# Down projection of a feed-forward block: seven products for eight over 24 of its 32 inner tiles

**Profiler page.** One profiled execution on the slowest core, in us unless ns is written; L12 is line 12 of the kernel. 1 busy time (PEld: TensorE's weight loads), 2 busy tenths in 40 slices (PEclk: granted clock), 3 DMA queues, 4 the chain that ended last, 5 costly groups with the idle time before them and its releaser, 6 DMA issues. The chain is left out here.

```text
span 2500.0 us, 29594 instructions
## 1 busy us (share of the span) xinstructions
PE 2421.5 (97%) x11540; PEld 1995.7 (80%) x11540; DVE 1515.9 (61%) x1395; ACT 821.0 (33%) x965; POOL 1246.4 (50%) x687
## 2 busy tenths in 40 slices
PE   7999999899999999999999999999999999999998
PEld 6888888677778888878877778888888878888776
DVE  4986998326765666652435886767767643222575
ACT  5234443455412332330014533333333411000432
POOL 2336887545444545523353265656555533333663
PEclk9999999999999999999999999999999999999999
DMA  6222234687666666653232122222222343112432
GB/s 232 86 92 93 101 110 152 207 302 270 211 208 186 196 195 214 193 172 131 101 135 101 51 85 101 76 76 87 81 84 84 120 167 112 61 63 85 137 109 100
DMA packets 264805, 335.31 MB, mean 134 GB/s; under 512 B 44461, under 2 KB 217850, under 8 KB 259578
## 3 DMA queue, kind: packets, MB, share of 16 engines
q1 hardware_dynamic: 230954, 271.42, 32.5%
q10 hardware_dynamic: 33744, 62.40, 6.8%
HBM read 230.50 MB, written 103.28 MB: 134 GB/s over the span
## 5 line engine op out<-in xcount | busy, mean ns | idle before, releaser
L498 PE MATMUL ps<-act_hi,w_hi 128*128 128x512 f32 x1328 | 534.1, 402 | 9.3 <-DVE act_lo L2761 3.5
L502 PE MATMUL ps<-act_hi,w_lo 128*128 128x512 f32 x1328 | 518.5, 390 | 0.0
L501 PE MATMUL ps<-act_lo,w_hi 128*128 128x512 f32 x1328 | 517.9, 390 | 0.0
L483 POOL TENSOR_SCALAR w_hi<-w_raw 128x1024 fp32r<-128x1024 f32 x123 | 141.6, 1152 | 746.5 <-issue 676.0
L485 POOL TENSOR_TENSOR w_lo<-w_raw,w_hi 128x1024 fp32r<-128x1024 f32 x123 | 332.2, 2701 | 10.3
L498 PEld LDWEIGHTS ps<-act_hi,w_hi 128*128 128x128 f32 x1328 | 250.3, 188 | 66.7 <-issue 7.2
L501 PEld LDWEIGHTS ps<-act_lo,w_hi 128*128 128x128 f32 x1328 | 250.4, 189 | 53.1 <-issue 4.1
L502 PEld LDWEIGHTS ps<-act_hi,w_lo 128*128 128x128 f32 x1328 | 249.7, 188 | 52.8
L2050 POOL TENSOR_TENSOR w_lo<-sm,w_hi 128x512 fp32r<-128x512 f32 x120 | 209.0, 1742 | 115.6 <-ACT w_hi L2404 115.6
L2050 POOL TENSOR_TENSOR w_lo<-w_raw,w_hi 128x512 fp32r<-128x512 f32 x90 | 139.2, 1548 | 151.9 <-ACT w_hi L2404 151.9
L2166 PE MATMUL ps<-t,w_hi 128*128 128x512 f32 x480 | 186.9, 389 | 0.2 <-POOL w_lo L2050 0.2
(11 more groups left out here) (394 smaller groups left out, 5054.0 us busy)
## 6 DMA issues: line engine op xcount, KB each, us to landing
w_raw<-in_w_in_dram SPq DMA_DIRECT2D x34, 1024.0 KB, 6.6
spill<-ring_a ACTq DMA_DIRECT2D x36, 512.0 KB, 2.6
w_raw<-in_w_ffn_down_dram SPq DMA_DIRECT2D x18, 1024.0 KB, 4.9
w_raw<-in_w_ffn_up_dram SPq DMA_DIRECT2D x16, 1024.0 KB, 5.2
w_raw<-in_w_ffn_gate_dram SPq DMA_DIRECT2D x16, 1024.0 KB, 5.3
f_cm<-ring SPq DMA_DIRECT2D x32, 512.0 KB, 2.6
spill<-ring_b ACTq DMA_DIRECT2D x31, 512.0 KB, 4.4
qkv_a<-spill SPq DMA_DIRECT2D x7, 1536.0 KB, 7.6
```

Of the source, the lines that this page charges most:

```text
L483: nc.gpsimd.tensor_scalar(hi, raw, 1.0, 0.0, ALU.mult, ALU.add).then_inc(split_done, 1)
L498: first = nc.tensor.matmul(o, wh, mov[0][:, k, c], start=(k == 0), stop=False)
L501: nc.tensor.matmul(o, wh, mov[1][:, k, c], start=False, stop=False)
L502: last = nc.tensor.matmul(o, wl, mov[0][:, k, c], start=False, stop=(k == KD - 1))
```

**Starting point.**

- time before, median of 3 runs: 2496.48 us (2494.87 to 2498.51)
- the profiled execution: its own time / its span: 2501.76 us / 2500.0 us
- busy in the span: PE, DVE, POOL, ACT: 2421.5, 1515.9, 1246.4, 821.0 us (97%, 61%, 50%, 33%)
- mean granted TensorE clock: 0.988 of full speed
- DMA, mean over the span: 134 GB/s

**Reference program.**

```python
h = rms_norm(x, g_ffn_pre[i])
act = jax.nn.gelu(causal_dwconv(h @ w_ffn_gate[i], conv_ffn_w[i]) + conv_ffn_b[i], approximate=True)
f = (act * (h @ w_ffn_up[i])) @ w_ffn_down[i]
x = x + rms_norm(f, g_ffn_post[i])
e = jax.nn.sigmoid(x @ w_ple_gate[i]) * (p[i].astype(x.dtype) @ w_ple_proj[i])
x = x + rms_norm(e, g_ple_post[i])
```

**Modification.** The first four inner tiles stay as eight plain output tiles, the last four as they were. The 24 between become six blocks of four tiles (512 rows deep). A block has two groups of output channels; in each, the 512x512 weights and the 512x1024 activations are cut into quarters, and seven products of quarters or of sums of quarters (`s1` to `s4` of the weights, `t1` to `t4` of the activations) stand for eight. A product is 12 matmuls into one buffer of two banks. Of the seven, four are added into the output tiles directly and three into sums that are carried over all six blocks (`M1_SUM`, `M6_SUM`, `M7_SUM`) and mixed into the outputs at the end (`products_mixed`). The seven activation operands of a block lie in a ring of eleven places, each of which holds a high and a low part; the raw activations are loaded by quarters.

```diff
+    DN_BLOCKS = 6
+    DN_GROUPS, DN_FIRST = 2 * DN_BLOCKS, 2 * (FFN_GROUPS - 1)
...
+    DN_PRODUCTS = ("a11", "s1", "s2", "a12", "s3", "s4", "a22")
+    DN_HIGH = (0, 1, 3, 2, 4, 5, 6)
+    DN_SUMS = {"t1": (1, 1), "t2": (2, 2), "t3": (4, 3), "t4": (6, 4)}
+    DN_PLACE = (0, 1, 4, 5, 6, 7, 10, 11, 14, 2, 3)
+    M1_SUM, M6_SUM, M7_SUM = (dn_raw[c][:, :, :].rearrange("p a (g t) -> p a g t", g=2) for c in (8, 9, 12))
+    RAW12, RAW22 = (dn_raw[15][:, n, :] for n in range(2))
+    DN_POOL_LOW = (5, 4, 3, 6)
...
+    def dn_in(s, i):
+        name = DN_PRODUCTS[i]
+        return dn_quarter(s, name) if name[0] == "a" else by_gk(sm_d[:, SUM_AT[name][0], :])
+    def dn_quarter(s, name):
+        i, j = int(name[1]) - 1, int(name[2]) - 1
+        raw = w_raw[:, (Q_F1 + s) % 2, :].rearrange("p (j k g i c) -> p j i g k c", j=2, k=2, g=2, i=2)
+        return raw[:, j, i]
...
+    def dn_high(x, i):
+        return dn_op[DN_PLACE[(7 * x + i) % 11]][:, 0, :]
+    def dn_low(x, i):
+        return dn_op[DN_PLACE[(7 * x + i) % 11]][:, 1, :]
+    def dn_sum_of(x, i):
+        return dn_raw[DN_PLACE[(7 * x + i) % 11]][:, 1, :]
+    def dn_from(x, i):
+        return RAW22 if i == 5 else dn_sum_of(x, i)
+    def dn_place_free(eng, x, i):
+        n = 7 * x + i - 11
+        if n >= 0:
+            past(eng, prod_done, dn_count(2 * (n // 7) + 1, n % 7 + 1))
...
+        for name in ("b12", "b11", "b22", "b21"):
+            dn_load(sp, 0, name)
+        dn_group(0)
+        dn_group(1)
+        for name in ("b11", "b12", "b21", "b22"):
+            dn_load(sp, 1, name)
+        for x in range(2, DN_BLOCKS):
+            dn_group(2 * x - 2)
+            for name in ("b12", "b22", "b11"):
+                dn_load(sp, x, name)
+            dn_group(2 * x - 1)
+            dn_load(sp, x, "b21")
...
+        def moving_low(x, i):
+            pool.wait_ge(f_hi_done, 4 + 7 * x + DN_HIGH.index(i) + 1)
+            if i == 3:
+                past(pool, t_summed, 4 * x + 4)
+            nc.gpsimd.tensor_tensor(dn_low(x, i), dn_from(x, i), dn_high(x, i).bitcast(f32), ALU.subtract).then_inc(dn_lowed[0], 1)
+        for i in DN_POOL_LOW:
+            moving_low(0, i)
+        for s in range(DN_GROUPS):
+            for i in range(PRODUCTS):
+                past(pool, w_high, dn_count(s, i + 1))
+                j = PRODUCTS * s + i
+                nc.gpsimd.tensor_tensor(dn_slot(w_lo, j), dn_in(s, i), dn_slot(w_hi, j).bitcast(f32), ALU.subtract).then_inc(w_low[0], 1)
+                if s % 2 and s < DN_GROUPS - 1 and i in (5, 6):
+                    moving_low(s // 2 + 1, {5: 5, 6: 4}[i])
+                if s % 2 == 0 and s and i < 2:
+                    moving_low(s // 2, (3, 6)[i])
...
-        for block in range(D_FULL):
-            for n in range(8):
-                dn_unit(block, n)
...
+        def dn_product(s, i):
+            j, x = PRODUCTS * s + i, s // 2
+            past(pe, w_low, dn_count(s, i + 1))
+            if s % 2 == 0:
+                if i < 3:
+                    pe.wait_ge(f_lo_done, 4 + 3 * x + i + 1)
+                else:
+                    past(pe, dn_lowed, 4 * x + DN_POOL_LOW.index(i) + 1)
+            if j < NBUF:
+                wait_buffer(pe, O_D0, 8 + j)
+            else:
+                past(pe, evicted, dn_count(0, j - NBUF + 1))
+            wh, wl = dn_slot(w_hi, j), dn_slot(w_lo, j)
+            mh, ml = by_two(dn_high(x, i)), by_two(dn_low(x, i))
+            for g in range(2):
+                dst = ps[:, 2 * dn_buf(j) + g, :]
+                for k in range(2):
+                    nc.tensor.matmul(dst, wh[:, g, k, :], mh[:, k, :], start=(k == 0), stop=False)
+                    nc.tensor.matmul(dst, wh[:, g, k, :], ml[:, k, :], start=False, stop=False)
+                    last = nc.tensor.matmul(dst, wl[:, g, k, :], mh[:, k, :], start=False, stop=(k == 1))
+            last.then_inc(prod_done[0], 1)
+        for s in range(DN_GROUPS):
+            for i in range(PRODUCTS):
+                dn_product(s, i)
...
+        f_high(0)
+        past(act, prod_done, PRODUCTS * PAIRS)
+        for i in DN_HIGH:
+            moving_high(0, i)
+        for s in range(DN_GROUPS):
+            for i in range(PRODUCTS):
+                dn_weight_high(s, i)
+                if s % 2 and s < DN_GROUPS - 1 and i < 6:
+                    moving_high(s // 2 + 1, DN_HIGH[i])
+                if s % 2 == 0 and s and i == 0:
+                    moving_high(s // 2, 6)
+                if s == DN_GROUPS - 1 and i == 0:
+                    f_high(1)
...
+        def moving_sum(x, name):
+            n, nth = DN_SUMS[name]
+            past(dve, b12_in, 16 * (x + 1))
+            past(dve, b22_in if name != "t1" else b11_in, 16 * (x + 1))
+            if name == "t4":
+                past(dve, b21_in, 16 * (x + 1))
+            if nth > 1:
+                past(dve, t_summed, 4 * x + (2 if name == "t4" else 1))
+            dn_place_free(dve, x, n)
+            p, q = {"t1": (RAW12, dn_sum_of(x, 0)), "t2": (RAW22, dn_sum_of(x, 1)), "t3": (RAW22, RAW12),
+                    "t4": (dn_sum_of(x, 3), dn_sum_of(x, 2))}[name]
+            v.tensor_tensor(dn_sum_of(x, n), p, q, ALU.subtract).then_inc(t_summed[0], 1)
...
+        def weight_sums(s, names):
+            if s >= DN_GROUPS:
+                return
+            pair_wait(dve, DN_FIRST + s, None)
+            if s:
+                past(dve, w_low, dn_count(s - 1, 6))
+            for name in names:
+                x, y, op = {"s1": (dn_quarter(s, "a21"), dn_quarter(s, "a22"), ALU.add),
+                            "s3": (dn_quarter(s, "a11"), dn_quarter(s, "a21"), ALU.subtract),
+                            "s2": (by_gk(sm_d[:, 0, :]), dn_quarter(s, "a11"), ALU.subtract),
+                            "s4": (dn_quarter(s, "a12"), by_gk(sm_d[:, 1, :]), ALU.subtract)}[name]
+                at, count = SUM_AT[name]
+                if name in ("s2", "s4"):
+                    past(dve, w_sums, dn_count(s, 1 if name == "s2" else 3, 4))
+                v.tensor_tensor(by_gk(sm_d[:, at, :]), x, y, op).then_inc(w_sums[0], 1)
...
+        def dn_evict(s, i):
+            j, a = PRODUCTS * s + i, s % 2
+            past(dve, prod_done, dn_count(s, i + 1))
+            if s < 2 and i == 1:
+                past(dve, dn_mix, a + 1)
+            own = {0: M1_SUM, 2: M6_SUM, 4: M7_SUM}
+            src = ps[:, 2 * dn_buf(j):2 * dn_buf(j) + 2, :]
+            if i in own and s < 2:
+                last = v.tensor_copy(own[i][:, a], src)
             else:
...
+                dst = own[i][:, a] if i in own else dn_out_at(a, *{1: (1, 1), 3: (0, 0), 5: (0, 1), 6: (1, 0)}[i])
+                last = v.tensor_tensor(dst, src, dst, ALU.add)
+            last.then_inc(evicted[0], 1)
+        def products_mixed(a, step):
+            m1, m6, m7 = M1_SUM[:, a], M6_SUM[:, a], M7_SUM[:, a]
+            c11, c12, c21, c22 = (dn_out_at(a, n, h) for n, h in ((0, 0), (0, 1), (1, 0), (1, 1)))
+            out, x, y, need = ((c11, c11, m1, 0), (m1, m1, m6, 1), (c12, c12, c22, 0), (c12, c12, m1, 3), (m6, m1, m7, 2),
+                               (c21, c21, m6, 5), (c22, c22, m6, 5))[step]
+            if step == 0:
+                past(dve, evicted, dn_count(DN_GROUPS - 2 + a, 7))
+            past(dve, dn_mix, 2 + 7 * a + need)
+            v.tensor_tensor(out, x, y, ALU.add).then_inc(dn_mix[0], 1)
...
+        moving_sum(0, "t4")
+        weight_sums(0, ("s1", "s3", "s2", "s4"))
+        dn_out(3)
+        moving_low(0, 0)
+        first_parted(0)
+        moving_low(0, 1)
+        dn_out(4)
+        moving_low(0, 2)
+        dn_out(5)
+        dn_out(6)
+        dn_out(7)
+        first_parted(1)
+        for s in range(DN_GROUPS):
+            x = s // 2
+            for i in range(PRODUCTS):
+                dn_evict(s, i)
+                if i == 2:
+                    weight_sums(s + 1, ("s1", "s3"))
+                if i == 4:
+                    weight_sums(s + 1, ("s2", "s4"))
+                if x + 1 < DN_BLOCKS:
+                    if s % 2 == 0 and i in (3, 5):
+                        moving_sum(x + 1, {3: "t1", 5: "t2"}[i])
+                    if s % 2 and i in (0, 3):
+                        moving_sum(x + 1, {0: "t3", 3: "t4"}[i])
+                    if s % 2 and i in (1, 2, 5):
+                        moving_low(x + 1, {1: 0, 2: 1, 5: 2}[i])
+                elif s % 2:
+                    products_mixed(0, i)
+                    if i in (1, 3, 5, 6):
+                        last_low({1: 0, 3: 1, 5: 2, 6: 3}[i])
+        for step in range(7):
+            products_mixed(1, step)
+        past(dve, dn_mix, 16)
```

More of the change, by code:

```diff
@@ L141, in hybrid_block_kernel @@
     sub_p.close()
+    sub.close()
+    sub = ExitStack()
+    dn_op = [sb(f"dn_op{c}", [P, 2, SEQ], f32r, sub) for c in range(16)]
+    sub.close()
+    sub = ExitStack()
+    dn_raw = [sb(f"dn_raw{c}", [P, 2, SEQ], f32, sub) for c in range(16)]
     sub.close()
@@ L1749, in hybrid_block_kernel @@
```

(197 more changed lines are left out.)

2 lines of the change are left out of this document (removed).

**Forecast.** The prediction took TensorE as the limit: 33 us of matmuls saved, less 12 us of waits in six blocks and 6 us at the end, gives 15 us saved, 2481 us; it predicted 2480 us, range 2464 to 2500.

**Outcome.** About level: a run takes 0.28% more time than it did.

The changed kernel took 2505.14 us (median of 10 runs, 2500.85 to 2509.39) against 2498.10 us beside it: a ratio of 1.0028, 95% interval 1.0019 to 1.0036. The profiled execution has a span of 2505.5 us, 5.5 us more than before. From the first matmul of the down projection to the one after its last it took 364.7 us, before 354.0: 10.7 us more.

The account below looks back on a forecast made before the run.

Parts of the forecast that it names:

- The saving of 33 us: Down projection's middle: 144 matmuls fewer on TensorE's critical path at 0.231 us each, 33 us, if TensorE never waits.
- The first block started without a wait: Start of the middle blocks: filling the first block fits under the 44 us of the opening tiles.
- 2 us of waiting in each of six blocks: Six middle blocks: TensorE waits 2 us in each, 12 us, with VectorE practically full and GpSimd at 35 us.
- three products' lead: Middle blocks: four product buffers and four weight slots hide at most three products, 8 us.
- VectorE's size: Each 38.8 us block: VectorE's evictions, weight sums, activation sums and low parts take 38.2 us, practically full.
- The end: Last group: VectorE's 28 us against 19.4 us of products; closing four tiles wait for the last low part, about 6 us.
- The other side that was named: Blocks and last group: VectorE's long operations at 2.57 us cost 31 + 15 us, 2510 us; chance of slower 0.13.

**Why the prediction was wrong.**

The prediction was 2480 us (2464 to 2500): 33 us of matmuls saved, 12 us lost to waits in six blocks, 6 us at the end. The kernel became slower by 0.28%, to 2505 us. (A block is four inner tiles, 168 matmuls, 38.1 us at TensorE's full pace; six blocks stand between the opening and the closing four tiles.)

- **The main cause.** TensorE saved 144 x 0.227 = 33 us and lost more than that to new waits and to the slow clock behind them. From the first to the last matmul of the stage it took 364.7 us, before 354.0. Beyond its pace of 0.227 us a matmul it lost 48.7 us, of which 30.2 were waits; before it lost 5.3. So 43.4 us were lost against 32.7 saved. The largest part, 31 us, lay at the five boundaries between blocks; 12.1 lay in the closing tiles and 5.7 in the opening ones. At the boundaries VectorE's sum t4 (an activation operand of the next block) came late, ScalarE held the next weight high parts behind t4's operand, and GpSimd had four activation lows of 2.4 to 2.85 us among five weight lows. Moving two of GpSimd's operations and one of ScalarE's, with all the work kept, cut the block from 44.25 to 41.24 us and the kernel to 0.9983 of the one before: order on GpSimd and ScalarE, which were not full (31.4 and 15.2 us busy a block), turned the loss into a small gain. It isn't the only lever: with the old order and VectorE's weight sums cut to a quarter the block was 41.1 us as well, so the late chain is made by VectorE's load and the order together.
- **The saving of 33 us was right.** The products ran at the same pace as the old matmuls, 0.227 us between starts, wherever nothing stopped them. (The forecast's 0.231 holds four matmuls of the norm among the 384 that it was read from; 144 x 0.227 is 32.7 us.) The first block started without a wait, as forecast.
- **The step that failed: "2 us of waiting in each of six blocks".** It took the fill of VectorE and GpSimd (38.2 and 35 of 38.8 us) and let three products' lead hide all but 2 us, 12 us in all. Measured were two waits of 2.0 us at each of five boundaries, which cost 6.1 us each with the restarts and the clock: 31 us. GpSimd was in fact busy only 31.4 us a block, less than forecast, and was still the one that TensorE waited for: it stood idle for others' results and then had its long operations all at once. Moving GpSimd's operations alone gave 1.2 to 1.8 us a block, for ScalarE then held the chain with 9.04 us of waiting for t4; both moves gave 3.0. A sum of busy times can't show this; the order of the queues, which the diff lists, does.
- **The term that was left out: the clock.** At the five boundaries two waits of 2.0 us, 2.6 us of matmuls apart, were each time followed by 3.0 to 3.4 us at the lower of TensorE's two clock levels (1.2 for 2.4 GHz), with matmuls starting every 0.43 us for 0.227: 1.6 us lost a block, 8 in all. With the waits of the blocks filled by idle matmuls the granted clock of the products was 1.00 instead of 0.97 and they took 8 us less. The Trainium skill, "TensorE: Matmul & The Clock Gate", section "What's actually happening", says that an idle TensorE falls back from 2.4 to 1.2 GHz; the trace agrees in the two levels and in that the fall came behind idle time.
- **VectorE's size was too small, by the wrong mean.** 38.2 us a block were forecast and 40.6 of 44.25 measured. Evictions were right (1.21 us). The eight weight sums, 8.8 us in the forecast, took 12.2 in the block read. The low part was taken as 1.76 us, a mean over durations from 1.21 to 3.41 us; it became 2.43. GpSimd's fill alone doesn't set it: with GpSimd's and ScalarE's operations moved GpSimd was busy 33.8 of 41.24 us instead of 31.4 of 44.25, and the low part took 2.13 us. After the better order VectorE is what is left: busy 39.45 of 41.24 us, with 10.4 us of TensorE's waits on one of its low parts. The Trainium skill, "SBUF — State Buffer", section "Who interferes with whom", says that a VectorE instruction with two SBUF inputs contends with a GpSimd instruction that reads SBUF, that this contention is an exclusive lock, and that a VectorE instruction with at most one SBUF input, outside the modes that use two ports, doesn't contend. The trace agrees: the evictions, with one input from PSUM, took 1206 to 1225 ns throughout, and two-input sums of only 128 elements a partition took 277 to 2405 ns.
- **The end: the wait was right (6 forecast, 6.5 measured), its price was not.** The closing tiles took 12.1 us beyond their pace. Of these 1.7 are the four norm matmuls that stood there before too, so the price is 10.4 us: the wait, and 3.9 us of lower clock level and restarts. Making the closing low parts first moved the wait to the eviction of the closing tiles (7.7 us) and gained nothing; with the fourteen mixing sums cut to an eighth (the rest of each left out), on top of the better order, the closing tiles took 47.1 for 55.7 us. So it is the amount of VectorE's work at the end; the one other order that was run gained nothing.
- **The other side that was named** (long VectorE operations at 2.57 us, a block of 44 us, 2510 us in all) came close to the outcome, with 44.25 us and 2505 us. Its premise held in part: the low parts took 2.43 us. But VectorE was busy 40.6 us of the block and not 44, TensorE waited for GpSimd's weight lows, and much of the block's excess was order and clock. That its 31 us for the blocks equals the 31 measured is luck.

What stays open: no run took GpSimd's work away and left all else, so how much VectorE would need without its turns with GpSimd isn't measured; nor did a run move VectorE's own queue at the boundary, where the low part that is waited for after the better order stands behind a sum of 2.79 us and an eviction. The run with VectorE's weight sums cut to a quarter (41.1 us a block, 2495.59 us) doesn't settle it, since a short sum still waited its turn.

**What to carry to other kernels.**

When matmuls are traded for work on three other engines, follow one operand through the queues at the boundary between two blocks, engine by engine and in program order, and ask what each stands behind: an engine that is 70% busy can be the one that is waited for. Read a mean duration together with its minimum and maximum, since a wide spread (1.21 to 3.41 us here) can mean that it depends on what a neighbour does at the time. Count a repeated short wait on TensorE at more than its length: here 4.0 us of waiting cost 6.1 us a block, with the slow clock behind it, and 2.4 us of waiting cost 3.0 where the clock stayed up.

**What was not expected of the hardware.**

- The clock fell behind the pair of 2.0 us waits in all five later blocks of the changed kernel, and in none of the five with waits of 0.8 and 1.6 us (weight sums cut to a quarter). The length of the waits doesn't settle it: with the closing low parts made first one pair of the same length was followed by matmuls at full pace, with a granted clock of 1.00.

```profile
2227.86 0.50 PE L2353 MATMUL ps<-dn_op,w_hi 128*128 128x512 f32 x1 [1.99 <-POOL w_lo L2181]
...
2232.88 0.50 PE L2353 MATMUL ps<-dn_op,w_hi 128*128 128x512 f32 x1 [2.01 <-POOL w_lo L2181]
...
2235.00:2247.00 12.00, 12.00 (x54) 9.94 (x54) 11.12 (x11) 5.57 (x8) 6.78 (x6) 1.00 0.25 87
```

- VectorE and GpSimd, both at subtractions with two SBUF inputs, alternate by whole operations: 1.21 us became 3.41 on one, 1.30 became 2.29 on the other, and a quarter of the elements cut the mean of a weight sum (from the third group on) only from 1.51 to 1.11 us.
